# A decoder layer on eight cores: the stages of a block's normalization spread over several steps

**Profiler page.** The page is one execution under the profiler, slowest core; times in us unless marked ns, Lnnn a source line. Parts: engine busy times, 40 slices in busy tenths (PEclk is TensorE's granted clock), DMA queues, the critical chain, the costliest instruction groups (busy, mean ns, idle before and its releaser), DMA issues. The chain is left out here.

```text
span 1461.1 us, 19836 instructions; the slowest of 8 cores (1435.4 to 1461.1 us)
## 1 busy us (share of the span) xinstructions
PE 1051.4 (72%) x5712; PEld 524.2 (36%) x5712; DVE 835.0 (57%) x1113; ACT 797.7 (55%) x1138; POOL 278.6 (19%) x246
## 2 busy tenths in 40 slices
PE   2777887887878788464665559759958958905987
PEld 1333433343424243232332326425524524602433
DVE  1826373737272727045565489688858868941323
ACT  3938484848483837246546656765674684640000
POOL 2404141414140404003133030030030021030000
PEclk9989999999999999876656659757757866957999
DMA  9953232323232221495524342234225120006998
GB/s 215 169 136 108 84 105 87 109 87 105 88 107 98 95 84 58 142 245 137 144 66 137 116 136 75 69 91 129 58 70 162 44 83 19 1 26 219 312 315 309
DMA packets 136874, 176.78 MB, mean 121 GB/s; under 512 B 9024, under 2 KB 111424, under 8 KB 133696
## 3 DMA queue, kind: packets, MB, share of 16 engines
q1 hardware_dynamic: 125376, 158.21, 34.3%
q0 software_dynamic: 11392, 17.31, 6.0%
HBM read 124.63 MB, written 59.77 MB: 126 GB/s over the span
## 5 line engine op out<-in xcount | busy, mean ns | idle before, releaser
L642 ACT ACTIVATE Pb<-st_ps 128x1024 bf16<-128x1024 f32 x256 | 261.6, 1022 | 210.1 <-PE st_ps L624 201.7
L341 PE MATMUL pj_ps<-xsT,w 128*128 128x512 bf16 x1344 | 321.3, 388 | 10.6 <-DVE ta L369 9.2
L652 PE MATMUL ot_ps<-Pb,Vt 128*128 128x256 bf16 (+1 forms) x1280 | 198.6, 300 | 150.4 <-DVE acc L681 59.2
L644 DVE TENSOR_TENSOR Pb<-Pb,mask_sb 128x1024 bf16<-128x1024 bf16 x256 | 204.0, 797 | 92.8 <-ACT Pb L642 91.1
L374 POOL TENSOR_TENSOR tc<-ta,tb 128x512 f32<-128x512 f32 x104 | 156.4, 1504 | 414.6 <-DVE tb L372 414.6
L652 PEld LDWEIGHTS ot_ps<-Pb,Vt 128*128 128x128 bf16 x1280 | 123.8, 113 | 233.4 <-issue 210.6
L341 PEld LDWEIGHTS pj_ps<-xsT,w 128*128 128x128 bf16 x1344 | 130.5, 100 | 170.6 <-issue 35.4
L701 POOL TENSOR_TENSOR Rt<-Rt,Gc 128x512 f32<-128x512 f32 x64 | 74.9, 1170 | 454.1 <-ACT Rt L699 452.9
L369 DVE SCALAR_TENSOR_TENSOR ta<-pj_ps,gv,cosb 128x512 f32<-128x512 f32 x104 | 77.1, 742 | 142.2 <-PE pj_ps L341 142.1
L845 PE MATMUL op_ps<-wo,mt 128*128 128x512 bf16 x512 | 112.9, 382 | 61.3 <-DMA mt<-MTs 59.8
L624 PE MATMUL st_ps<-QTc,KTc 64*128 64x256 bf16 (+1 forms) x640 | 103.9, 307 | 54.2 <-ACT Pb L642 31.0
(11 more groups left out here) (46 smaller groups left out, 1102.0 us busy)
## 6 DMA issues: line engine op xcount, KB each, us to landing
xt<-x SPq DMA_DIRECT2D x32, 512.0 KB, 5.9
Vt<-Vs SPq DMA_DIRECT2D x8, 2048.0 KB, 15.4
x<-x SPq DMA_DIRECT2D x32, 512.0 KB, 10.9
out<-o SPq DMA_DIRECT2D x32, 512.0 KB, 10.4
Vs<-vst SPq DMA_DIRECT2D x32, 384.0 KB, 2.6
QTs<-o SPq DMA_DIRECT2D x64, 128.0 KB, 1.9
GTs<-g SPq DMA_DIRECT2D x64, 128.0 KB, 1.9
QTc<-QTs SPq DMA_DIRECT2D x8, 1024.0 KB, 7.3
```

What stands on the lines that cost most here:

```text
L341: op(PE, lambda e, pslot=pslot, dc=dc, bs=bs: e.matmul(pj_ps[pslot][:], lhsT=w16[:, dc, col0:col0 + 128], rhs=xsT[bs][:, dc, :], start=(dc ...
L642: op(ACT, lambda e: e.activation(out=Pb[pb][:], in_=st_ps[stb][:], func=AF.Exp), reads=[r_st[stb]], writes=[r_Pb[pb]])
L644: op(DVE, lambda e: e.tensor_tensor(out=Pb[pb][:], in0=Pb[pb][:], in1=mask_sb[:, mi, :], op=ALU.mult), reads=[r_mask], writes=[r_Pb[pb]])
L652: op(PE, lambda e: e.matmul(ot_ps[ob][:, col:col + n], lhsT=Vt[vs_][:, vunit, 128 * hl:128 * hl + 128], rhs=Pb[pb][:, 128 * pos:128 * pos ...
```

**Timings so far.**

| what | value |
|---|---|
| time, median of two runs | 1463.22 us (1457.76 to 1468.68) |
| profiled execution: its own time, span of its slowest core | 1462.64 us, 1461.1 us |
| attention phase in the trace, about | 505 to 1317 us of the span |
| busy share of the span | PE 72%, DVE 57%, ACT 55%, POOL 19% |
| job exponential on ACT, line 642 | 256 of 1.022 us, 210.1 us idle before them |
| gate multiply on POOL, line 701 | 64 of 1.170 us |
| numerator products on DVE, line 704 | 64 of 0.681 us, 100.6 us idle before them, ended by POOL |
| sequence of Ln, Ln, Exp on ACT, lines 693, 696, 699 | 64 times three of 0.63 us |

**Reference program.**

```python
hdn = rmsnorm(x, norm_gain[i])
proj = jnp.einsum("bsd,de->bse", hdn, w_in[i])
q_a, k_a, v_a, g_a, q_b, k_b, v_b, g_b = jnp.split(proj, split_at, axis=-1)
...   # per-head RMS norm and rotary positions on q and k
o_a, _, _ = banded_attention(q_a, k_a, v_a, A_WINDOW - 1, sinks=sinks_a[i])
o_a = o_a.reshape(b, S, A_WIDTH).astype(x.dtype) * jax.nn.silu(g_a)
...
o_b = dilated_attention(q_b, k_b, v_b)   # (window, dilation) = (128,1), (512,4), (2048,16),
                                         # merged by their softmax denominators
o_b = o_b.reshape(b, S, B_WIDTH).astype(x.dtype) * jax.nn.silu(g_b)
mixed = jnp.concatenate([o_a, o_b], axis=-1)
x = x + jnp.einsum("bse,ed->bsd", mixed, w_out[i])
```

**Modification.** The one function that finalized a block is split in four: ACT, POOL, DVE and store. A step now takes four blocks at different stages: the store of block t-3, the products of block t-2, the gate multiply of block t-1 and Ln, Ln and Exp of block t, put into the engines' programs in that order. A pair takes eleven steps and not eight. The load of a later pair's gate follows the eleventh step. On the host, the cosine and sine tables are computed in double precision throughout.

```diff
-    def finalize_block(c, sl, j):
-        if True:
-            cs_ = slice(512 * j, 512 * j + 512)
-            jb = j % 2
-            ra0, ra1 = r_accb[0][j], r_accb[1][j]
-            rR = r_Rtb[jb]
-            op(ACT, lambda e, cs_=cs_, jb=jb: e.activation(out=Rt[0:64, jb, :], in_=acc[0][64:128, cs_],
-                                                           func=AF.Ln),
-               reads=[ra0], writes=[rR])
-            op(ACT, lambda e, cs_=cs_, jb=jb: e.activation(out=Rt[64:128, jb, :], in_=acc[1][0:64, cs_],
-                                                           func=AF.Ln),
-               reads=[ra1], writes=[rR], partial=True)
-            op(ACT, lambda e, jb=jb: e.activation(out=Rt[:, jb, :], in_=Rt[:, jb, :], func=AF.Exp, scale=-1.0),
-               reads=[], writes=[rR])
-            op(POOL, lambda e, cs_=cs_, jb=jb: e.tensor_tensor(out=Rt[:, jb, :], in0=Rt[:, jb, :],
-                                                               in1=Gc[sl][:, cs_], op=ALU.mult),
-               reads=[r_Gc[sl]], writes=[rR])
-            op(DVE, lambda e, cs_=cs_, jb=jb: e.tensor_tensor(out=Mx[0:64, jb, :], in0=acc[0][0:64, cs_],
-                                                              in1=Rt[0:64, jb, :], op=ALU.mult),
-               reads=[ra0, rR], writes=[r_Mx[jb]])
-            op(DVE, lambda e, cs_=cs_, jb=jb: e.tensor_tensor(out=Mx[64:128, jb, :], in0=acc[1][64:128, cs_],
-                                                              in1=Rt[64:128, jb, :], op=ALU.mult),
-               reads=[ra1, rR], writes=[r_Mx[jb]], partial=True)
-            op(POOL, lambda e, cs_=cs_, jb=jb: e.dma_start(out=MTs[c][:, cs_], in_=Mx[:, jb, :]),
-               reads=[r_Mx[jb]], writes=[r_MTs[c]], dsem=d_mx[jb], partial=(j > 0))
+    def fin_act(c, sl, j):
+        cs_ = slice(512 * j, 512 * j + 512)
+        jb = j % 2
+        rR = r_Rtb[jb]
+        op(ACT, lambda e: e.activation(out=Rt[0:64, jb, :], in_=acc[0][64:128, cs_], func=AF.Ln),
+           reads=[r_accb[0][j]], writes=[rR])
+        op(ACT, lambda e: e.activation(out=Rt[64:128, jb, :], in_=acc[1][0:64, cs_], func=AF.Ln),
+           reads=[r_accb[1][j]], writes=[rR], partial=True)
+        op(ACT, lambda e: e.activation(out=Rt[:, jb, :], in_=Rt[:, jb, :], func=AF.Exp, scale=-1.0),
+           reads=[], writes=[rR])
+
+    def fin_pool(c, sl, j):
+        cs_ = slice(512 * j, 512 * j + 512)
+        jb = j % 2
+        op(POOL, lambda e: e.tensor_tensor(out=Rt[:, jb, :], in0=Rt[:, jb, :], in1=Gc[sl][:, cs_], op=ALU.mult),
+           reads=[r_Gc[sl]], writes=[r_Rtb[jb]])
+
+    def fin_dve(c, sl, j):
+        cs_ = slice(512 * j, 512 * j + 512)
+        jb = j % 2
+        rR = r_Rtb[jb]
+        op(DVE, lambda e: e.tensor_tensor(out=Mx[0:64, jb, :], in0=acc[0][0:64, cs_], in1=Rt[0:64, jb, :],
+                                          op=ALU.mult),
+           reads=[r_accb[0][j], rR], writes=[r_Mx[jb]])
+        op(DVE, lambda e: e.tensor_tensor(out=Mx[64:128, jb, :], in0=acc[1][64:128, cs_],
+                                          in1=Rt[64:128, jb, :], op=ALU.mult),
+           reads=[r_accb[1][j], rR], writes=[r_Mx[jb]], partial=True)
+
+    def fin_store(c, sl, j):
+        cs_ = slice(512 * j, 512 * j + 512)
+        jb = j % 2
+        op(POOL, lambda e: e.dma_start(out=MTs[c][:, cs_], in_=Mx[:, jb, :]),
+           reads=[r_Mx[jb]], writes=[r_MTs[c]], dsem=d_mx[jb], partial=(j > 0))
+
+    FIN_STAGES = [fin_act, fin_pool, fin_dve, fin_store]
...
-    fin_q = []
+
+    fin_state = {"c": None, "sl": None, "t": 0}
+
+    def fin_active():
+        return fin_state["c"] is not None
 
     def fin_step():
-        c_, sl_, j_ = fin_q.pop(0)
-        finalize_block(c_, sl_, j_)
-        if not fin_q and c_ + 2 < 8:
-            load_G(c_ + 2)
+        c_, sl_, t = fin_state["c"], fin_state["sl"], fin_state["t"]
+        for st_i in (3, 2, 1, 0):
+            j_ = t - st_i
+            if 0 <= j_ < NBLK:
+                FIN_STAGES[st_i](c_, sl_, j_)
+        fin_state["t"] = t + 1
+        if t + 1 >= NBLK + 3:
+            fin_state["c"] = None
+            if c_ + 2 < 8:
+                load_G(c_ + 2)
 
     for kind, item in seq:
...
-            if fin_q:
+            if fin_active():
                 fin_step()
             if len(pending) > LAG:
                 stage_b(pending.pop(0))
...
         else:
             while pending:
                 stage_b(pending.pop(0))
-            while fin_q:
+            while fin_active():
                 fin_step()
             c, sl = item
-            fin_q = [(c, sl, j) for j in range(NBLK)]
+            fin_state.update(c=c, sl=sl, t=0)
...
-    inv = (np.float32(10000.0) ** (-np.arange(half, dtype=np.float32) / np.float32(half))).astype(np.float32)
-    pos = np.arange(S, dtype=np.float32)
-    ang = (pos[:, None] * inv[None, :]).astype(np.float32)
-    cos = np.cos(ang.astype(np.float64)).astype(np.float32)
-    sin = np.sin(ang.astype(np.float64)).astype(np.float32)
+    inv = 10000.0 ** (-np.arange(half, dtype=np.float64) / half)
+    ang = np.arange(S, dtype=np.float64)[:, None] * inv[None, :]
+    cos = np.cos(ang).astype(np.float32)
+    sin = np.sin(ang).astype(np.float32)
```

**Predicted.** A new ring of ScalarE and VectorE through the halves of Rt was to bind at 5.5 us a step: +32 us for seven pairs, 10 back in the eighth, a few off for late stores, net about +18; 1481 us, 1464 to 1502.

**After the run.** Change in run time: +2.2%.

| | before | after |
|---|---|---|
| time, median | 1463.31 us (10 runs) | 1495.01 us (11 runs) |
| ratio, 95% interval | | 1.0222 (1.0192 to 1.0252) |
| profiled execution: its own time, span of its slowest core | 1462.64, 1461.1 us | 1488.31, 1486.8 us |
| start of the first Ln of the first pair | 655.1 us | 654.5 us |
| from there to the first Ln of the last pair (seven pairs beside jobs) | 613.2 us | 647.9 us |

The account below looks back on a forecast made before the run.

Parts of the forecast that it names:

- GpSimd's ring: Kernel before, pair finalized beside jobs: store waits for both products, next gate multiply stands behind the store; 4.04 us a step.
- this new ring: Changed kernel, beside jobs: ScalarE's Ln waits for VectorE's mask and products of block t-2; binds in six of eleven steps.
- The forecast step: ScalarE in the changed kernel: exponential 1.02, waits 0.80, 1.47 and 0.15, three activations of 0.63, hand-overs about 0.2; 5.5 us.
- The seven pairs beside jobs: Pairs finalized while jobs run: +4.6 us for each of seven pairs, +32 us.
- the first eleven jobs of a pair: Jobs 0 to 10 from a pair's first exponential: 42.5 us before, 47.1 us after.
- I take off a few more: Deduction from the loss for stores that landed late and held GpSimd; a few us, leaving net about +18 us.
- The last pair: Eighth pair, no jobs beside it: the 4.04 us ring gives way to 2.5 us, so 10 us come back.
- The ring from Ln to the products: Eighth pair after the change: half of Ln to product, (2.1 + 1.3 + 1.6) / 2 = 2.5 us.
- The sum: Whole kernel: +32 us, 10 us back, a few more off for late stores; net about +18 us.
- the line of 2%: Whole kernel's boundary between same and slower; chances given were 0.07 faster, 0.61 same, 0.32 slower.
- The strongest way to the other side: Beside jobs: VectorE catches up in steps with little work and hides ScalarE's wait; near 1450 us, no chance of its own.
- The granted clock as the cause: Rival in the follow-up forecasts: lower clock, 0.807 against 0.819, makes the time; 1490 to 1500 us unless it rises; no chance given.

**Why the prediction was right, and which terms were off.**

The direction was right, and so was the mechanism. The prediction said that the change takes away GpSimd's ring (multiply, products, store, next multiply, 4.04 us a step) and closes another: ScalarE's exponential, VectorE's mask behind it, the products of two blocks earlier behind the mask, and then Ln, which must wait for those products because they read the half of `Rt` that it overwrites.

**The main cause is this new ring.** The forecast step was 5.5 us; the trace of the changed kernel has 5.46, with ScalarE idle 2.48 us ahead of Ln, and 110.7 us in all ahead of 45 of the 64. Two runs show that it makes the loss, which is 2.2% (1495.0 against 1463.3 us) for the change as it stands. With the products put ahead of the mask in VectorE's order, and the same instructions and buffers, the kernel took 1400.9 us against 1460.6 of the kernel before, run beside it on the same chip. With a third buffer of `Rt` the changed kernel took 1440.2 us. A third buffer in the kernel before changed nothing (1463.2 against 1460.6 us, interval of the ratio 0.9994 to 1.0036), so the buffer gains only where the change had closed the ring.

**The seven pairs beside jobs: forecast +32 us, less a few for late stores.** Measured +34.7, late stores included. The forecast set the first eleven jobs of a pair at 42.5 us before and 47.1 after. From the pair's first Ln to the twelfth mask, in the mean of eight cores, the traces have 44.0, 43.3 and 41.6 us before in mixer A and 42.2, 41.6, 41.7 and 41.4 in mixer B; after, 46.3, 46.1 and 45.8 in mixer A and 48.4, 48.1, 48.6 and 46.3 in mixer B. The means over the seven, 42.3 and 47.1, hit the forecast, and this is in part luck. Where one stops counting matters: from the first exponential to the twelfth the means are 42.2 and 45.5, because ScalarE then stands ahead of VectorE and the rest of the loss falls in the jobs that follow. And beside jobs of mixer B the step before was 4.32 us and not the 4.04 of the forecast, and the late stores are in these means, which the forecast took off by themselves.

**The step that failed is "I take off a few more" for late stores: the deduction came to nothing.** In mixer A such stores did cost less after. Before, on the slowest core, one step in each of the first three pairs took 7.8, 7.2 and 6.8 us where nearly all others took 4.04, and after, no step there took more than 5.8. In mixer B the change met late stores of its own. In the first three pairs beside its jobs, the step between the tenth and eleventh mask took 3.6, 4.3 and 4.8 us, where the other four pairs have 2.8; in it a product waited for the landing of an earlier store on three, seven and seven of the eight cores. These waits, 0.7, 1.4 and 1.9 us in the mean of the cores, are most of that excess. The longest is in the pair with +8.4, on the slowest core:

```profile
1123.74 0.68 DVE L708 TENSOR_TENSOR Mx<-acc,Rt 64x512 bf16<-64x512 f32 x1 [4.80 <-DMA MTs<-Mx]
```

The load of a later pair's gate (1024 KB) had been issued at 1117.02 us; that this load held up the store is argued and not shown. On the slowest core of each, GpSimd waited 26.5 us for landings of stores before and 34.9 us after.

**The last pair: forecast -10 us, measured -7.4.** The ring from Ln to the products was sized at 2.5 us a block. It takes 3.08 (2.51 and 3.65 in turn), and in every second block the later product lasts 1.68 us and not 0.69. With the change for the last pair alone the kernel gained 7.7 us (1452.9 against 1460.6), which confirms this term's sign and its place.

**The sum: forecast +18 us, measured +31.7 in the medians.** The traced executions differ by 29.0 us in the mean of the cores; of the 11 us between that and the forecast, 7 are in the seven pairs, 3 in the last pair, and the rest outside of both. The time fell in the upper part of the range of 1464 to 1502 us. Against the line of 2%, whose far side was given a chance of 0.32, it is not decided: the ratio is 1.0222, and its interval, 1.0192 to 1.0252, has that line inside.

**The strongest way to the other side** was that VectorE would catch up and hide ScalarE's wait, near 1450 us. It could not, because VectorE itself waits in the ring: its idle time ahead of the mask rose from 92.8 to 215.0 us. The granted clock as the cause fell too: no TensorE instruction stands in the ring, and cores at 0.807 and 0.808 differ by 39.5 us between the two kernels. Nor are the new host tables the cause: the kernel with the change for the last pair alone has them and took 7.7 us less than the kernel before.

What stays open is why the stores landed late; no run isolated them.

**What to carry to other kernels.**

When stages are spread over steps on engines that work in order, write down for each step what each engine has ahead of what, and follow every buffer back to its last reader: if that reader now stands behind something that the writer's own step produces, the buffer is no longer double but closes a ring over the step. Here one move of the oldest block's work to the front of the step turned a loss of 2.2% into a gain of 4.2%. A wait that vanishes (VectorE's for GpSimd, 100.6 to 9.5 us) says nothing until the idle time ahead of its neighbours has been read as well.

**What the runs showed of the hardware.**

A VectorE operation on two tensors in SBUF got much longer when a GpSimd multiply ran at the same time. In the last pair after the change, VectorE:

```profile
1315.19 0.68 DVE L708 TENSOR_TENSOR Mx<-acc,Rt 64x512 bf16<-64x512 f32 x1 [2.97 <-POOL Rt L701]
1315.98 1.68 DVE L711 TENSOR_TENSOR Mx<-acc,Rt 64x512 bf16<-64x512 f32 x1
1317.69 0.68 DVE L708 TENSOR_TENSOR Mx<-acc,Rt 64x512 bf16<-64x512 f32 x1
1318.48 0.69 DVE L711 TENSOR_TENSOR Mx<-acc,Rt 64x512 bf16<-64x512 f32 x1
```

and GpSimd:

```profile
1315.96 1.15 POOL L701 TENSOR_TENSOR Rt<-Rt,Gc 128x512 f32<-128x512 f32 x1 [0.94 <-ACT Rt L695]
```

The same product took 1.68 us beside the multiply (1315.96 to 1317.11) and 0.69 us without one. With the third buffer the mask took 2.18 us beside a multiply and mostly 0.69 elsewhere, and this is 1.5 of that kernel's 4.3 us a step in mixer B. The multiply kept its 1.15 and 1.17 us in these two places.

With the products ahead of the mask it was the other way round:

```profile
948.80 1.35 POOL L701 TENSOR_TENSOR Rt<-Rt,Gc 128x512 f32<-128x512 f32 x1 [1.19 <-ACT Rt L695]
```

The second product had started 0.36 us earlier (948.44) and kept its 0.69 us, and the multiply grew to 1.35; the mask that started at 949.66, while the multiply still ran, took 1.05 us.

The Trainium skill, "SBUF — State Buffer", section "Who interferes with whom", says that a VectorE instruction with two SBUF inputs contends with a GpSimd instruction that reads SBUF; these rows agree. Its section "SBUF: two separate sides" also says that whichever of the two is first holds the ports and the other waits. The rows with the products ahead of the mask agree. The mask of 2.18 us does not, by the recorded starts: it started 0.44 us ahead of the multiply and was still the one that got longer.

Counted over all cores in the traces of the six kernels, what goes with the difference is what GpSimd did just before. Where the multiply did not follow straight on the issue of a store, as in the row above (it had waited 1.19 us for ScalarE), a product that started 0.29 to 0.61 us ahead of it kept its length in all 302 cases, and the multiply took up to 1.41 us. Where it did follow straight on such an issue, as beside the mask of 2.18 us (957.44 after 956.84 + 0.58), a mask or product that started up to 0.48 us ahead of it got longer, to 1.75 to 2.21 us, in 728 of 734 cases. Masks and products that started 0.50 us or more ahead of such a multiply kept their 0.67 to 0.69 us. Why is open; no run moved the store away from the multiply.
